# Sums of squares made ahead of the last residual, a root that takes the last group, and halves of h by twos in a decoder trunk

## The chip, the cores and the metric

One Trainium2 chip, one of its cores. The metric is the device time of the whole kernel in microseconds. Before the change the median of three runs is 2096.26 us (2095.01 to 2097.05).

## The reference, cut to what matters

```python
def rms_norm(x, gain):
    xf = x.astype(jnp.float32)
    y = xf * lax.rsqrt(jnp.mean(xf * xf, axis=-1, keepdims=True) + EPS)
    return (y * gain.astype(jnp.float32)).astype(x.dtype)

def modulate(h, shift, scale):
    return h * (1.0 + scale[:, None, :]) + shift[:, None, :]

    for l in range(DEPTH):                      # 2 layers
        mod = cond @ w_mod[l] + b_mod[l]
        sh1, sc1, g1, sh2, sc2, g2 = jnp.split(mod, N_MOD, axis=-1)
        h = modulate(rms_norm(x, norm_gain[l, 0]), sh1, sc1)
        ...                                     # y: attention (layer 0), pooling mixer (layer 1)
        x = x + g1[:, None, :] * y
        h = modulate(rms_norm(x, norm_gain[l, 1]), sh2, sc2)
        x = x + g2[:, None, :] * conv_ffn(h, w_up[l], conv_w[l], conv_b[l], w_down[l])
    return rms_norm(x, final_gain)
```

256 tokens, 2048 channels, all in float32. There are five norms: 0 ahead of the attention, 1 ahead of the MLP of layer 0, 2 ahead of the pooling mixer, 3 ahead of the MLP of layer 1, and 4, the last one.

## The kernel before, in words

Every engine runs a program of its own, written out by hand; semaphores order them, and the order of the calls in a program is the order on that engine. SyncE's queue loads the weights in units of 512 x 512 into four buffers `raw`. ScalarE (ACT) copies each half of a unit to `w_hi`, rounded to float32r, and VectorE (DVE) makes the rest, `w_lo`, the raw half less `w_hi` (both are `split`; L1032 is ScalarE's helper, L1372 VectorE's line). The activations are split the same way, `h_hi` and `h_lo`, and TensorE (PE) makes three products for each pair of tiles (L636 to L638 for transposed outputs, L664 to L666 for outputs by token). GpSimd's queue loads the weights of the modulation, which VectorE multiplies and sums (L1386) between its other steps.

The residual stream `x_tok` holds the tokens on partitions, as two blocks `a` of 128 tokens by 2048 channels, in four column groups of 512. The last product ahead of a norm ends one column group after the other. For each, `residual` (for the pooling mixer `pool_residual`) on VectorE multiplies the two PSUM banks by the gate row (L1476, L1786) and adds them to `x_tok` (L1480, L1790), and `squares` on ScalarE squares the group and sums it by the engine's accumulator into `ssq[:, n, a, cg]`. The accumulator's read is an instruction of its own in the trace.

At a boundary (norms 1, 2 and 3), behind the last residual:

- `norm_stats` (VectorE): the sum over the four groups (L1410), times 1/D plus epsilon (L1411).
- `root` (ScalarE): one square root for both token blocks. All lines of ScalarE appear as L1032, that of its helper.
- `norm_rstd` (VectorE): the reciprocal (L1416).
- `normalized(n, c)`: group `c` of `x_tok` times the reciprocal, block 0 on VectorE (L1433), block 1 on ScalarE. Groups 0 and 1 come at once, 2 and 3 behind the first four tiles.
- `transposes` (PE, L740): each group becomes four tiles of 128 channels by 256 tokens in PSUM, 16 tiles in all.
- `modulate`: for each tile t, VectorE's `scaled` (the scale step, L1451) applies gain, scale and shift from PSUM to `tmpn`, ScalarE copies it to `h_hi`, and VectorE's `h_rest` (the rest, L1458) makes `h_lo`. The tiles go in fours; at norms 1 and 3 splits of weight units stand behind the first and the second four, and the next split behind the last; at norm 2 a split stands behind the first four, and splits with copies of a product (`pool_evict`) behind the second and the third.

Within four tiles VectorE's order is scale step 0, scale step 1, rest 0, scale step 2, rest 1, scale step 3, rest 2, rest 3. PE's products take `h` by pairs of tiles: a half unit waits for the rests of both of its tiles. At norm 2 PE also makes gate rows, which ScalarE copies (`gate_copy`) around its squares, and the third of these copies stands ahead of its root; a product with the pooling matrix there waits for the scale steps of the first 12 tiles (`pool_tokens`), whose PSUM banks it takes over. At norm 3 the residuals of groups 2 and 3 stand one behind the other in VectorE's program. At norm 4 only the reciprocal and the outputs follow (L1809).

Of the kernel before, what the change touches and what calls it, by code (L numbers as in the profile page):

```python
# [34 lines left out]
def decoder_trunk(nc, x, c, w_mod, b_mod, norm_gain, w_attn_in, b_forget, w_attn_out, w_pool,  # L35
# [7 lines left out]
    QT = SEQ // P  # L43
# [28 lines left out]
    with ExitStack() as ctx:  # L72
# [957 lines left out]
        def _(act):  # L1030
            def A(o, i, f, **kw):
                return nc.scalar.activation(o, i, f, **kw)  # L1032
# [30 lines left out]

            def root(n):
                act.wait_ge(ms_ready, n + 1)
                A(nrm[:, n, 2, :], nrm[:, n, 1, :], ACT.Sqrt).then_inc(rt_ready, 1)

            def sqrt_table():
                A(scrap[:, :], ones[:, 0:1], ACT.Sqrt)
# [283 lines left out]
        def _(dve):  # L1353
# [3 lines left out]
            def step(ins):  # L1357

                ins.then_inc(dve_step, 1)
                steps[0] += 1  # L1360
                dve.wait_ge(dve_step, steps[0])
# [44 lines left out]

            def norm_stats(n):

                dve.wait_ge(sq_ready, 8 * n + 8)
                step(V.reduce_sum(nrm[:, n, 0, :], ssq[:, n, :, :], AX_X))  # L1410
                V.tensor_scalar(nrm[:, n, 1, :], nrm[:, n, 0, :], 1.0 / D, EPS, ALU.mult, ALU.add).then_inc(ms_ready, 1)  # L1411

            def norm_rstd(n):

                dve.wait_ge(rt_ready, n + 1)
                V.reciprocal(nrm[:, n, 3, :], nrm[:, n, 2, :]).then_inc(rn_ready, 1)  # L1416
                dve.wait_ge(rn_ready, n + 1)

# [41 lines left out]

            def modulate(n, tiles):

                for t in tiles:
                    scaled(n, t)
                    if t > tiles[0]:
                        h_rest(n, t - 1)
                h_rest(n, tiles[-1])

            def residual(g, used, slot, row, col, gates, before):

# [151 lines left out]
            for pos in range(POS0, 64):  # L1622
                if pos == 26:
                    dve.wait_ge(f_dve, 3)
                attention_steps(pos)
                if mod_sum_at(pos) is not None:
                    mod_bias(mod_sum_at(pos), 0, mod_sum_at(pos))
                for ch, j in mod_at(pos):
                    piece(ch, j, (ch + 1) % 2)
                if START - 3 <= pos + 2 < 65:  # L1630
                    split((pos + 2) // 4, (pos + 2) % 4)
                attention_ends(pos)
                if pos < START:
                    part_add(pos)
                n = pos - 48
                if n == 15:
                    norm_gain_vec(1)
                if n in (6, 7, 11, 15):
                    cg = {6: 0, 7: 1, 11: 2, 15: 3}[n]
                    residual(G_OUT + cg, 2 * (pos + 1), cg % 2, grow_out, 512 * cg, cg + 1, 2 * cg if cg else None)  # L1640

            def conv_taps(l, dst, first_tile, slot, c0):
# [15 lines left out]
            def mlp(l):  # L1658
                q, g, gi = QUAD_FFN[l], G_FFN[l], 11 * l
                ch = 44  # L1660
                gates, before = 4 * l + 4, 32 * l + 8

                def chunk_pieces(quad, j):
                    for c, p in MLP_AT[mlp_step(quad, j)] if l == 0 else ():
                        piece(c, p, (c + 1) % 2)

                def chunk_bias(quad, j):
                    c = MLP_SUM.get(mlp_step(quad, j)) if l == 0 else None
                    if c is not None and c < 24:
                        gate_row(c)  # L1670
                    elif c is not None:
                        mod_bias(c, c // CHUNKS, c % CHUNKS)

                for g0, n in BLOCKS:
                    last_block = n == 3

                    def up_pair(i):
                        for half in range(2):
                            for ks in range(4):
                                j = 4 * half + ks  # L1680
                                first = isinstance(i, int) and i == g0 == 0
                                if first and j == 1:
                                    split(q + 2 * i, j + 2)
                                if l == 0:
                                    chunk_pieces(q + 2 * i, j)
                                elif g0 == 0 and j in (1, 2, 5, 6):
                                    p0 = 2 * (1, 2, 5, 6).index(j)
                                    for p in (p0, p0 + 1):
                                        piece(i + ch, p, 0)
                                if not (first and j < 2):  # L1690
                                    split(q + 2 * i, j + 2)
                                if l == 0:
                                    chunk_bias(q + 2 * i, j)
                                if ks == 3:
                                    conv_taps(l, (ya, yg)[half], 4 * i + (4 * g0 + FT * half), half,
                                              8 * i + (8 * (gi + g0) + 4 * half))
                        for b in range(2):
                            dve.wait_ge(silu_done, 2 * i + (2 * (gi + g0) + b + 1))
                            dve.wait_ge((bank0_free, bank1_free)[b], g + 2 * i + 1)
                            V.tensor_tensor(yg[:, 2 * b:2 * b + 2, :], yg[:, 2 * b:2 * b + 2, :],  # L1700
                                            ya[:, 2 * b:2 * b + 2, :], ALU.mult).then_inc(gg_ready, 1)
                        for b in range(2):
                            dve.wait_ge(ghi_ready, 2 * i + (2 * (gi + g0) + b + 1))
                            V.tensor_tensor(g_lo[:, ds(4 * i + 2 * b, 2), :], yg[:, 2 * b:2 * b + 2, :],
                                            g_hi[:, ds(4 * i + 2 * b, 2), :].bitcast(F32),
                                            ALU.subtract).then_inc(glo_ready, 1)
                        if l == 1 and g0 == 0:
                            gate_row(i + ch)

                    if l == 0 or g0 == 0:  # L1710
                        for i in range(n):
                            up_pair(i)
                    else:
                        with dve.Fori(0, n) as i:
                            up_pair(i)
                    q += 2 * n
                    g += 2 * n
                    if g0 == 0:
                        dve.wait_ge(mod_ready, 24 * (l + 1))
                    if not last_block:  # L1720
                        for i in range(2):
                            for j in range(8):
                                chunk_pieces(q + 2 * i, j)
                                split(q + 2 * i, j + 2)
                                chunk_bias(q + 2 * i, j)
                                if j % 4 == 3:
                                    residual(g + 2 * i + j // 4, 8 * q + 16 * i + 2 * j + 2, j // 4, grow_mlp,
                                             1024 * i + 512 * (j // 4), gates, 4 * i + (before + 2 * (j // 4)))
                        q += 4
                        g += 4  # L1730
                        before += 8
                    else:
                        for u in range(12):
                            chunk_pieces(q, u)
                            if l == 0 and u == 8:
                                dve.wait_ge(mod_ready, 24 + 12)
                                V.tensor_tensor(gps[:, :], mods[:, 96 + G1:96 + G1 + KT], prm[:, PSC:PSC + KT],
                                                ALU.mult).then_inc(gps_ready, 1)
                                norm_gain_vec(2)
                            if u < 11 and 4 * q + u + 2 < UNITS:  # L1740
                                split(q + (u + 2) // 4, (u + 2) % 4)
                            chunk_bias(q, u)
                            if u % 3 == 2:
                                cg = u // 3
                                residual(g + cg, 8 * q + 2 * u + 2, cg % 2, grow_mlp, 512 * cg, gates, before + 2 * cg)

            def boundary(n, second, third):
                norm_stats(n)
                norm_rstd(n)
                normalized(n, 0)  # L1750
                normalized(n, 1)
# [44 lines left out]
            pool_residual(1)  # L1796
            pool_evict(3)
            pool_residual(2)
            pool_residual(3)
            boundary(3, (QUAD_FFN[1], 1), (QUAD_FFN[1], 2))  # L1800
            mlp(1)

            norm_stats(4)
            norm_rstd(4)
            for b in range(8):
                cg, a = b // 2, b % 2
# [27 lines left out]
```

## Time and profile before

| what | value |
|---|---|
| median of three runs | 2096.26 us (2095.01 to 2097.05) |
| the profiled execution | span 2094.6 us, 36723 instructions; the page gives no other time of it |
| PE busy | 2030.2 us (97%) |
| VectorE busy | 1631.6 us (78%) |
| ScalarE busy | 1012.0 us (48%) |
| GpSimd busy | 308.1 us (15%) |
| the chain that ended last | PE 86%, DVE 6%, issue 3%, ACT 2%, DMA 2% |

The span runs from the first to the last instruction. Busy time is an average over all stages; what a step is worth is read where it stands, from the timeline: start, duration, engine, line, operation, output and inputs, count, and in brackets the idle time ahead and the engine that ended it.

### The profile page before, as it was taken

Reading aid. Unit: us, or ns where it says so; the run is one execution under the profiler, and the core shown is the slowest. Engines: PE = TensorE matmul, PEld = TensorE weight load, DVE = VectorE, ACT = ScalarE, POOL = GpSimd, SP = SyncE. Lnnn points to the kernel's source line nnn.
Section 4 is the critical chain, followed back from the end, with each engine's and each line's share of the span. In section 5 each row is a group of like instructions: output and inputs, shape, how many; then the busy total and the mean of one; then the engine's idle time right before and its main releaser. Section 6 shows DMA issues by size and latency. Waiting matters only on the chain.

```text
span 2094.6 us, 36723 instructions
## 1 busy us (share of the span) xinstructions
PE 2030.2 (97%) x13730; PEld 1876.4 (90%) x13730; DVE 1631.6 (78%) x2277; ACT 1012.0 (48%) x1347; POOL 308.1 (15%) x459
## 2 busy tenths in 40 slices
PE   3999999998999999999999999899999999999998
PEld 3888989888999889999899987799988999889986
DVE  5786898987899988898989977888765565556565
ACT  4323675545555444554445455554443454434453
POOL 3232342220111221121122100011000000000000
PEclk8999999999999999999999999999999999999999
DMA  9999899884889999888998874487655555565552
GB/s 360 355 356 329 299 336 331 298 308 173 303 313 317 333 349 338 297 308 310 363 326 322 314 268 140 141 298 279 239 190 188 185 185 184 182 200 165 197 181 101
DMA packets 235842, 558.28 MB, mean 267 GB/s; under 512 B 14024, under 2 KB 15032, under 8 KB 235192
## 3 DMA queue, kind: packets, MB, share of 16 engines
q1 hardware_dynamic: 180408, 355.03, 49.1%
q0 software_dynamic: 55296, 201.35, 26.7%
q8 instruction: 94, 1.54, 0.3%
q14 instruction: 44, 0.36, 0.1%
HBM read 554.23 MB, written 2.10 MB: 266 GB/s over the span
## 4 chain that ended last, share of the span: by engine, by line
PE 86%; DVE 6%; issue 3%; ACT 2%; DMA 2%; POOL 0%; DVEq 0%; ACTq 0%; POOLq 0%
PE ps L636 16%; PE ps L638 16%; PE ps L637 16%; PE ps L664 10%; PE ps L666 10%; PE ps L665 10%; PE ps L684 3%; DVE w_lo L1372 2%; DVE macc L1386 1%; PE ps L681 1%; PE ps L702 1%; DMA mraw<-in_w_mod 1%; ACT w_hi L1032 1%; ACT work L1032 1%; DMA early<-in_w_mod 1%
## 5 line engine op out<-in xcount | busy, mean ns | idle before, releaser
L1032 ACT ACTIVATE w_hi<-raw 128x1024 fp32r<-128x1024 f32 x640 | 666.1, 1056 | 769.3 <-PE ps L638 483.5
L1372 DVE TENSOR_TENSOR w_lo<-raw,w_hi 128x1024 fp32r<-128x1024 f32 x640 | 766.8, 1225 | 339.9 <-ACT w_hi L1032 339.3
L636 PE MATMUL ps<-h_hi,w_hi 128*128 128x256 f32 x3200 | 913.7, 286 | 1.4 <-DVE w_lo L1372 1.2
L638 PE MATMUL ps<-h_hi,w_lo 128*128 128x256 f32 x3200 | 906.7, 283 | 0.0
L637 PE MATMUL ps<-h_lo,w_hi 128*128 128x256 f32 x3200 | 906.7, 283 | 0.0
L636 PEld LDWEIGHTS ps<-h_hi,w_hi 128*128 128x128 f32 x3200 | 615.7, 192 | 4.9 <-issue 4.7
L637 PEld LDWEIGHTS ps<-h_lo,w_hi 128*128 128x128 f32 x3200 | 615.8, 192 | 2.1 <-issue 1.9
L638 PEld LDWEIGHTS ps<-h_hi,w_lo 128*128 128x128 f32 x3200 | 615.4, 192 | 0.0
L1386 DVE SCALAR_TENSOR_TENSOR macc<-mraw,cond,macc 128x512 f32<-128x512 f32 x620 | 427.8, 746 | 52.7 <-DMA mraw<-in_w_mod 44.4
L521 POOL DMA_DIRECT2D mraw<-in_w_mod x358 | 258.7, 723 | 1176.5 <-DVE macc L1386 868.4
L664 PE MATMUL ps<-w_hi,g_hi 128*128 128x512 f32 x832 | 326.1, 392 | 1.5 <-DVE w_lo L1372 1.5
L666 PE MATMUL ps<-w_hi,g_lo 128*128 128x512 f32 x832 | 323.9, 389 | 0.0
L665 PE MATMUL ps<-w_lo,g_hi 128*128 128x512 f32 x832 | 323.8, 389 | 0.0
L664 PEld LDWEIGHTS ps<-w_hi,g_hi 128*128 128x128 f32 x832 | 156.2, 188 | 34.4 <-issue 2.6
L666 PEld LDWEIGHTS ps<-w_hi,g_lo 128*128 128x128 f32 x832 | 156.2, 188 | 32.9
L665 PEld LDWEIGHTS ps<-w_lo,g_hi 128*128 128x128 f32 x832 | 156.2, 188 | 31.9 <-issue 0.2
L1650 DVE SCALAR_TENSOR_TENSOR work<-ps,prm,work 128x255 f32<-128x255 f32 (+1 forms) x352 | 141.0, 473 | 0.0
L1032 ACT ACTIVATE macc<-mraw,cond 128x512 f32<-128x512 f32 x96 | 63.8, 712 | 53.4 <-DMA mraw<-in_w_mod 53.2
L1032 ACT ACTIVATE work<-ps,prm 128x256 f32<-128x256 f32 x176 | 84.2, 558 | 0.0
L1032 ACT ACTIVATE work<-work 128x512 f32<-128x512 f32 (+1 forms) x68 | 40.4, 595 | 71.3 <-DVE work L1650 48.3
L684 PE MATMUL ps<-work,raw 128*128 128x256 f32 x256 | 58.8, 392 | 5.2 <-DMA raw<-in_w_attn_in 5.2
L684 PEld LDWEIGHTS ps<-work,raw 128*128 128x128 f32 x256 | 50.4, 198 | 12.8 <-issue 5.2
(164 smaller groups left out, 1139.0 us busy)
## 6 DMA issues: line engine op xcount, KB each, us to landing
mraw<-in_w_mod POOLq DMA_DIRECT2D x358, 512.0 KB, 6.5
raw<-in_w_up SPq DMA_DIRECT2D x176, 1024.0 KB, 5.3
raw<-in_w_down SPq DMA_DIRECT2D x88, 1024.0 KB, 5.9
raw<-in_w_attn_in SPq DMA_DIRECT2D x48, 1024.0 KB, 8.7
raw<-in_w_attn_out SPq DMA_DIRECT2D x16, 1024.0 KB, 7.3
work<-in_w_mod POOLq DMA_DIRECT2D x12, 512.0 KB, 8.7
early<-in_w_mod POOLq DMA_DIRECT2D x8, 512.0 KB, 12.6
raw<-in_w_pool SPq DMA_DIRECT2D x4, 1024.0 KB, 5.4
```

Source lines behind the costliest of these rows:

```text
L521: pool.dma_start(slot, w_mod[l, 256 * j:256 * j + 256, ds(512 * c_l, 512)] .rearrange("(k p) n -> p k n", p=P)).then_inc(landed, 16)
L636: mm(o, wh, ah, start=st, stop=False, skip_group_check=True)
L637: mm(o, wh, al, start=False, stop=False, skip_group_check=True)
L638: i = mm(o, wl, ah, start=False, stop=last_half and kk == 1, skip_group_check=True)
L664: mm(o, ah, w_hi[:, s, kk, :], start=st, stop=False)
L665: mm(o, ah, w_lo[:, s, kk, :], start=False, stop=False)
L666: i = mm(o, al, w_hi[:, s, kk, :], start=False, stop=sp_)
L684: i = mm(bank_tile(slot, t), w[:, t * P:(t + 1) * P], xnT[:, k, :], start=st and t % 2 == 0, stop=sp_, skip_group_check=True)
L1032: return nc.scalar.activation(o, i, f, **kw)
L1372: V.tensor_tensor(w_lo[:, s, :, :], raw[:, j % 4, h * 1024:(h + 1) * 1024].rearrange("p (k n) -> p k n", k=2), w_hi[:, s, :, :].bitcast(F3 ...
L1386: V.scalar_tensor_tensor(macc[:, a, kk, :], mod_slot(c_all, j)[:, kk, :], cond[:, k:k + 1], macc[:, a, kk, :], ALU.mult, ALU.add).then_inc ...
L1650: i = V.scalar_tensor_tensor(dst[:, t, sh:SEQ], bank_tile(slot, t)[:, 0:SEQ - sh], prm[:, ds(first_tile + CWcol(l, tap) + t, 1)], dst[:, t ...
```

## The change

`root` now waits for all squares, and takes the sum of squares of the last column group itself: for each token block one square root of ssq[3]/D plus a bias per partition. The bias is what `norm_stats` makes, which now sums three groups only, waits for six of the eight squares, and is called ahead of the last residual: in the output projection (norm 1), in both MLPs (norms 2 and 4) and between the third and the fourth `pool_residual` (norm 3). `norm_rstd` waits for two roots. `modulate` on VectorE takes the tiles by twos: two scale steps, then both rests.

```diff
             def root(n):
                 act.wait_ge(ms_ready, n + 1)
-                A(nrm[:, n, 2, :], nrm[:, n, 1, :], ACT.Sqrt).then_inc(rt_ready, 1)
+                act.wait_ge(sq_ready, 8 * n + 8)
+                for a in range(QT):
+                    A(nrm[:, n, 2, a:a + 1], ssq[:, n, a, 3:4], ACT.Sqrt, scale=1.0 / D,
+                      bias=nrm[:, n, 1, a:a + 1]).then_inc(rt_ready, 1)
...
             def norm_stats(n):
 
-                dve.wait_ge(sq_ready, 8 * n + 8)
-                step(V.reduce_sum(nrm[:, n, 0, :], ssq[:, n, :, :], AX_X))
+                dve.wait_ge(sq_ready, 8 * n + 6)
+                step(V.reduce_sum(nrm[:, n, 0, :], ssq[:, n, :, 0:3], AX_X))
                 V.tensor_scalar(nrm[:, n, 1, :], nrm[:, n, 0, :], 1.0 / D, EPS, ALU.mult, ALU.add).then_inc(ms_ready, 1)
 
             def norm_rstd(n):
 
-                dve.wait_ge(rt_ready, n + 1)
+                dve.wait_ge(rt_ready, 2 * n + 2)
...
             def modulate(n, tiles):
 
-                for t in tiles:
+                for t in tiles[::2]:
                     scaled(n, t)
-                    if t > tiles[0]:
-                        h_rest(n, t - 1)
-                h_rest(n, tiles[-1])
+                    scaled(n, t + 1)
+                    h_rest(n, t)
+                    h_rest(n, t + 1)
...
+                    if cg == 3:
+                        norm_stats(1)
                     residual(G_OUT + cg, 2 * (pos + 1), cg % 2, grow_out, 512 * cg, cg + 1, 2 * cg if cg else None)
...
+                            if u == 11:
+                                norm_stats(2 * l + 2)
                             if u % 3 == 2:
                                 cg = u // 3
                                 residual(g + cg, 8 * q + 2 * u + 2, cg % 2, grow_mlp, 512 * cg, gates, before + 2 * cg)
...
             def boundary(n, second, third):
-                norm_stats(n)
                 norm_rstd(n)
...
             pool_residual(2)
+            norm_stats(3)
             pool_residual(3)
...
-            norm_stats(4)
             norm_rstd(4)
```

The lines of the changed kernel are 3 to 6 higher than those of the kernel before (L1410 is L1413, L1786 is L1792), so the order is shown of each apart. First VectorE between the pooling mixer and norm 3, before: products (`work`) and adds (`x_tok`) of the third and the fourth residual, then sum, mean and reciprocal (`nrm`).

```order
L1786 TENSOR_TENSOR work<-ps,work 128x512 x2
L1790 TENSOR_TENSOR x_tok<-x_tok,work 128x512 x2
L1786 TENSOR_TENSOR work<-ps,work 128x512 x2
L1790 TENSOR_TENSOR x_tok<-x_tok,work 128x512 x2
L1410 TENSOR_REDUCE nrm<-ssq 128x2
L1411 TENSOR_SCALAR nrm<-nrm 128x2
L1416 RECIPROCAL nrm<-nrm 128x2
```

The same place in the changed kernel.

```order
L1792 TENSOR_TENSOR work<-ps,work 128x512 x2
L1796 TENSOR_TENSOR x_tok<-x_tok,work 128x512 x2
L1413 TENSOR_REDUCE nrm<-ssq 128x2
L1414 TENSOR_SCALAR nrm<-nrm 128x2
L1792 TENSOR_TENSOR work<-ps,work 128x512 x2
L1796 TENSOR_TENSOR x_tok<-x_tok,work 128x512 x2
L1419 RECIPROCAL nrm<-nrm 128x2
```

Sum and mean have moved ahead of the fourth residual, behind which only the reciprocal is left. Next VectorE over tiles 4 to 7 and the split behind them, at norms 1 and 3, before (scale steps write `work`, rests write `h_lo`).

```order
L1451 TENSOR_SCALAR work<-ps,amul,mods 128x256 x2
L1458 TENSOR_TENSOR h_lo<-work,h_hi 128x256
L1451 TENSOR_SCALAR work<-ps,amul,mods 128x256
L1458 TENSOR_TENSOR h_lo<-work,h_hi 128x256
L1451 TENSOR_SCALAR work<-ps,amul,mods 128x256
L1458 TENSOR_TENSOR h_lo<-work,h_hi 128x256 x2
L1372 TENSOR_TENSOR w_lo<-raw,w_hi 128x1024 x2
```

The same four tiles in the changed kernel.

```order
L1454 TENSOR_SCALAR work<-ps,amul,mods 128x256 x2
L1461 TENSOR_TENSOR h_lo<-work,h_hi 128x256 x2
L1454 TENSOR_SCALAR work<-ps,amul,mods 128x256 x2
L1461 TENSOR_TENSOR h_lo<-work,h_hi 128x256 x2
L1375 TENSOR_TENSOR w_lo<-raw,w_hi 128x1024 x2
```

The third scale step has moved behind the second tile's rest. Last ScalarE at norm 1, from the squares of the last group to the first copies of `h_hi`.

```order
 L1032 ACTIVATE work,ssq<-x_tok 128x512 x2
-L1032 ACTIVATE nrm<-nrm 128x2
+L1032 ACTIVATE nrm<-ssq,nrm 128x1 x2
 L1032 ACTIVATE work<-x_tok,nrm 128x512 x2
 L1032 ACTIVATE h_hi<-work 128x256 x3
```

One root of two columns has become two of one column, which read `ssq` as well as `nrm`; no load of a table has come in.

## Rows read from the trace of the kernel before

**Rows 1.** Timeline, PE: stops around norm 1, norm 2 and norm 3.

```profile
497.61 3.65 PE L740 MATMUL ps<-ident,work 128*128 128x128 f32 x16 [5.08 <-ACT work L1032]
501.29 0.55 PE L636 MATMUL ps<-h_hi,w_hi 128*128 128x256 f32 x1
...
521.65 0.36 PE L636 MATMUL ps<-h_hi,w_hi 128*128 128x256 f32 x1
...
1279.82 2.05 PE L740 MATMUL ps<-ident,work 128*128 128x128 f32 x16 [1.91 <-DVE work L1433]
1283.05 0.47 PE L664 MATMUL ps<-w_hi,h_hi 128*128 128x512 f32 x1 [1.19 <-DVE h_lo L1458]
...
1297.71 0.67 PE L1005 MATMUL ps<-work,pmat 128*128 128x512 f32 x1 [0.81 <-DVE work L1451]
...
1348.31 0.35 PE L636 MATMUL ps<-h_hi,w_hi 128*128 128x256 f32 x1 [0.42 <-DVE w_lo L1372]
```

**Rows 2.** Timeline, VectorE: the splits behind the last tiles of norm 1.

```profile
520.28 4.63 DVE L1372 TENSOR_TENSOR w_lo<-raw,w_hi 128x1024 fp32r<-128x1024 f32 x4 [0.46 <-ACT w_hi L1032]
```

**Rows 3.** Timeline, both engines: last accumulator read, root, reciprocal, first normalized groups, norm 1.

```profile
495.69 0.19 ACT L1032 ACTIVATION_READ_ACCUMULATOR work<-x_tok 128x1 f32 x1
...
496.30 0.20 ACT L1032 ACTIVATE nrm<-nrm 128x2 f32<-128x2 f32 x1 [0.43 <-DVE nrm L1411]
496.54 0.17 DVE L1416 RECIPROCAL nrm<-nrm 128x2 f32<-128x2 f32 x1 [0.27 <-ACT nrm L1032]
496.74 1.33 ACT L1032 ACTIVATE work<-x_tok,nrm 128x512 f32<-128x512 f32 x2 [0.23 <-DVE nrm L1416]
```

**Rows 4.** Groups by line, ScalarE: squares, and copies with a scale per partition.

```profile
L1032 ACT ACTIVATE work<-x_tok 128x512 f32<-128x512 f32 x32 | 19.9, 622 | 49.4 <-DVE x_tok L1480 46.7 <-DVE x_tok L1790 2.7
...
L1032 ACT ACTIVATE work<-x_tok,nrm 128x512 f32<-128x512 f32 x12 | 8.3, 711 | 0.7 <-DVE nrm L1416 0.7
```

**Rows 5.** Timeline, ScalarE at norm 2: third gate row and root.

```profile
1277.88 0.58 ACT L1032 ACTIVATE work<-ps 128x512 f32<-128x512 f32 x1
1278.41 0.20 ACT L1032 ACTIVATE nrm<-nrm 128x2 f32<-128x2 f32 x1
```

**Rows 6.** Timeline, both engines ahead of norm 3: third and fourth residual, third group's read.

```profile
1317.87 1.28 DVE L1790 TENSOR_TENSOR x_tok<-x_tok,work 128x512 f32<-128x512 f32 x2
...
1319.28 1.29 DVE L1786 TENSOR_TENSOR work<-ps,work 128x512 f32<-128x512 f32 x2
1319.73 0.19 ACT L1032 ACTIVATION_READ_ACCUMULATOR work<-x_tok 128x1 f32 x1
```

**Rows 7.** Timeline, VectorE, then ScalarE: tiles 4 to 7 of norm 1.

```profile
505.95 0.99 DVE L1451 TENSOR_SCALAR work<-ps,amul,mods 128x256 f32<-128x256 f32 x2
507.04 0.42 DVE L1458 TENSOR_TENSOR h_lo<-work,h_hi 128x256 fp32r<-128x256 f32 x1
507.38 0.54 DVE L1451 TENSOR_SCALAR work<-ps,amul,mods 128x256 f32<-128x256 f32 x1
...
508.17 0.54 DVE L1451 TENSOR_SCALAR work<-ps,amul,mods 128x256 f32<-128x256 f32 x1
...
506.52 0.87 ACT L1032 ACTIVATE h_hi<-work 128x256 fp32r<-128x256 f32 x2 [1.93 <-DVE work L1451]
...
508.74 0.42 ACT L1032 ACTIVATE h_hi<-work 128x256 fp32r<-128x256 f32 x1 [0.37 <-DVE work L1451]
509.07 1.99 ACT L1032 ACTIVATE w_hi<-raw 128x1024 fp32r<-128x1024 f32 x2
```

**Rows 8.** Timeline, ScalarE: third tile's half and the split of norm 1.

```profile
500.74 0.42 ACT L1032 ACTIVATE h_hi<-work 128x256 fp32r<-128x256 f32 x1 [0.56 <-DVE work L1451]
...
502.60 1.99 ACT L1032 ACTIVATE w_hi<-raw 128x1024 fp32r<-128x1024 f32 x2
```

**Rows 9.** Busy time by stretch at norms 1 and 2: each engine, PEclk, DMA share, GB/s.

```profile
497.00:502.00 5.00, 4.36 (x19) 4.01 (x20) 3.62 (x9) 3.17 (x8) 0.00 (x0) 0.50 0.00 0
...
1280.00:1283.00 3.00, 1.87 (x16) 1.50 (x14) 2.41 (x6) 1.99 (x6) 0.00 (x0) 1.00 0.00 0
```

## The prediction

> **What bounds the kernel now.** I read the page first: PE is busy for nearly all of the span, as the table above has it, so a change among the small steps of norms can only count where PE stands still. So I went to the timeline at the three boundaries (norms 1, 2 and 3) and to the end (norm 4), looked for PE's waits, and followed each back. PE has 5.08 us without work ahead of the transposes of norm 1, 1.91 us ahead of those of norm 2 [rows 1], and norm 3 is like norm 1. These are the stretches in which the squares, the root and the first two normalized groups are made, so time saved there reaches PE.
>
> What comes behind the transposes differs. At norm 1 the 16 transposes end at 497.61 + 3.65 = 501.26, and the first product starts at 501.29: PE did not wait for any half of h. It then runs without a break for 20 us, and its next stop is at 521.65 [rows 1], for the w_lo that starts at 520.28 and itself stood 0.46 us for ScalarE's w_hi [rows 2]. So from 497 to 520 the bound is the relay of VectorE and ScalarE over the 16 tiles and two splits, and PE runs ahead of it. Norm 3 ends in the same way: PE waits 0.42 us for w_lo at 1348.31. At norm 2 PE does wait for halves: 1.19 us at 1283.05 for the rest of tile 1, and 0.81 us at 1297.71 for a scaled tile, the last of the third four [rows 1].
>
> **Part 1: the root takes the last group.** Before, the last accumulator read ends at 495.69 + 0.19 = 495.88, and the reciprocal starts at 496.54: 0.66 us, in which VectorE's sum and its mean with epsilon stand between two hand-overs [rows 3]. The change takes these two out and puts in a second root and a bias operand. No row shows a square root with an operand per partition. The nearest: a 128x512 Square takes 622 ns, a 128x512 Copy with a scale per partition 711 ns [rows 4], so such an operand costs 0.09 us, and a root some 0.20 + 0.09 = 0.29 us. Two of those Copies take 1.33 us where one takes 0.71 [rows 3, 4], so the second starts 0.09 us before the first ends, and two roots take about 0.49 us. ScalarE's wait for its own accumulator read and the hand-over to VectorE are some 0.03 and 0.04 us (the latter from 496.30 + 0.20 to 496.54). New chain: 0.03 + 0.49 + 0.04 = 0.56, where 0.66 was; the gain is 0.10 us. If the bias were free, two roots would take 0.31 and the gain 0.28; if ScalarE's wait for itself cost the whole 0.43 us that it stood idle for VectorE, the chain would be 0.96 and the loss 0.30. I take 0.10, because the operand's price is a row of the same engine.
>
> At norms 1, 3 and 4 that is the chain: -0.10 each. At norm 2 it isn't: between the squares and the root ScalarE copies a gate row from 1277.88, and its root starts at 1278.41 [rows 5], right behind that copy. VectorE's two steps were hidden under it, so nothing is saved, and the pair of roots costs 0.49 in place of 0.20: +0.29 us. Norm 0 lies beside the first weights (its reciprocal stands behind a VectorE product whose data land late) and counts nothing.
>
> **Part 2: the sum is made ahead of the last residual.** At norms 1, 2 and 4 VectorE waits some us for PE before that residual, and the squares of the third group were made far earlier, so the early sum is free. At norm 3 it isn't. There the last two residuals follow at once: the adds of the third start at 1317.87, the products of the fourth at 1319.28, and ScalarE's squares of the third group end only at 1319.73 + 0.19 = 1319.92 [rows 6]. VectorE now stands until then with the fourth residual queued behind: sum at about 1319.94, 0.02 behind; the mean one small step later, about 1320.14 (such a step lasts 0.17, and the next waits for its end); the product some 0.09 behind the mean, since VectorE's steps start about 0.08 before the end of the one ahead (a rest lasts 0.42 us, the scale step behind it starts 0.34 later [rows 7]): 1320.23 in place of 1319.28, +0.95 us. The residual feeds the last squares and with them the whole boundary; nothing covers it, since PE has ended and waits.
>
> **Part 3: the halves by twos.** The instructions are the same; only VectorE's order changes. I follow tiles 4 to 7 from their first scale step at 505.95 [rows 7]. Before: the pair of scale steps, the rest of the first at +1.09 (507.04), the third scale step at +1.43, the rest of the second, the fourth scale step at +2.22 (508.17), its h_hi at 508.74. Now the rest of the second stands before the third scale step, and it needs the second h_hi: ScalarE's pair runs from 506.52 for 0.87, to +1.44, and a rest starts 0.10 behind (506.52 + 0.42 to 507.04): +1.55. The third scale step follows 0.34 behind it (507.04 to 507.38), at +1.88, the fourth 0.46 later at +2.34, in place of +2.22: **+0.12 us** for four tiles. ScalarE's split follows the fourth h_hi at once (509.07), and the next four tiles follow the split, so each four pass the 0.12 on.
>
> In the first four more is lost: there ScalarE runs without idle time from the third h_hi (500.74) over two normalized groups and the fourth h_hi to the split at 502.60 [rows 8]. The third scale step moves from +1.43 to +1.88, and all of that goes on: **+0.45 us**. What is gained is that tile 1's rest is ready 0.35 us earlier; PE can use it only at norm 2, where the next wait takes it back.
>
> Norms 1 and 3: 0.45 + 3 x 0.12 = +0.81 us each. Norm 2: PE's last wait is for the fourth scale step of the third four, 0.45 + 0.12 + 0.12 = +0.69 us; from there on it has work until norm 3.
>
> **The sum.** Norm 1: 0.81 - 0.10 = +0.71. Norm 2: 0.69 + 0.29 = +0.98. Norm 3: 0.95 + 0.81 - 0.10 = +1.66. Norm 4: -0.10. Together **+3.25 us** on the span of the profiled execution, 2094.6, the only time of it that the page gives. The runs' median, 2096.26, lies 1.7 us above that span, and I add the sum to it: **2099.5 us**. With the bias free it is 4 x 0.18 less, +2.6; with ScalarE's wait for itself at the dear end, 0.40 more at three norms, +4.5. About 0.2%, 4.2 us, is what a measurement of this kernel can tell from no change, so the likeliest is a small loss that measures as no change; alone, that case spans 2098.4 to 2100.6 with the runs' scatter.
>
> **Rivals.**
> (a) *ScalarE's wait for its own accumulator decides.* If that wait is over 0.33 us, rather than the 0.03 assumed, the saved hand-overs are given back threefold and the sum passes 4.2; at 0.43 it is +4.5, 2100.8 us, slower. For it: no row shows ScalarE waiting for an accumulator read of its own. Against it: the 0.43 us for which the root waited before [rows 3] held two VectorE steps and two hand-overs, so one hand-over is a small part of them. 0.08.
> (b) *TensorE's clock falls at norm 2.* PE's transposes there take 2.05 us for 16, at norm 1 3.65 us [rows 1]: the granted clock was 1.00 there (2.4 GHz) and 0.50 (1.2 GHz) at norm 1 [rows 9], after 1.91 and 5.08 us of idleness. Norm 2's idle stretch becomes 2.2 us. If that is enough, the four transposes that the first scale step needs take (3.65 - 2.05) x 4/16 = 0.40 us longer; PE's later waits at norm 2 are for the relay and hide the rest: +3.7, 2099.9 us. The Trainium skill, TensorE: Matmul & The Clock Gate (What's actually happening), has idleness as the cause of the lower clock and calls the moment of the change run-variable; the two boundaries agree with the former, no run here shows the latter. 0.08.
> (c) *The pairs pay.* If the end of a boundary were PE's after all, part 3 would cost nothing and norm 2 would keep its 0.35 us: -0.10 + 0.29 - 0.35 + 0.85 - 0.10 = +0.6, 2096.9 us. For it: PE's wait at 1283.05 is for the very rest that comes earlier. Against it: PE's stops at 521.65 and 1348.31, both for w_lo, behind the relay. 0.10.
> (d) *A true gain* needs over 4.2 us, while the four chains from accumulator to reciprocal hold 4 x 0.66 = 2.6 us in all. 0.04, for what I do not see.
>
> **How the numbers follow.** The forecast has 0.70; its end and the scatter of about 1 us put a seventh of it over the 4.2 us. Slower: 0.10 of it, 0.08 of (a), 0.02 of (b): 0.20. Faster: 0.04. Same: 0.76. The range takes in (a), (b) and nearly (c), with the scatter at the upper end: 2096.8 to 2101.6.
>
> **What the changed profile would show.** At norm 3 a wait of about 0.8 us of VectorE for ScalarE ahead of the sum, and the fourth residual some 1 us behind the third. At all norms two roots of about 0.29 us, 0.2 us apart, and 0.56 us from the last accumulator read to the reciprocal at norms 1, 3 and 4. From a four's first scale step to its fourth h_hi 2.91 us in place of 2.79. PE's stop ahead of the w_lo of norm 1 grows from about 0.3 us to about 1.1 us. I am wrong if that stop does not grow, if the fourth residual is not late, or if a table load stands ahead of a root.

## The result, and the profile after

The changed kernel takes 2098.14 us (median of 20 runs, 2096.16 to 2101.09), the kernel before 2095.20 us in 20 runs (2093.16 to 2097.05). The ratio is 1.0015, 95% interval [1.0009, 1.0021]: about 3 us slower, below the 0.2% that one measurement tells from no change, but told apart by this many runs. The forecast was +3.25 us.

The two profiled executions do not show that by their spans, 2094.4 us after and 2094.6 before. The profile of the changed kernel is of its fastest run, 2096.16 us.

Single executions scatter by 4 to 5 us in both kernels, and the time follows the mean granted clock of TensorE: the seven runs of the changed kernel at 0.994 take 2096.20 to 2097.98 us, the four at 0.991 2100.22 to 2101.09. At equal clock the shift stays: at 0.994 the changed kernel averages 2096.88 us, and the kernel before 2094.19 in its ten such runs beside e1 below.

In the profiles much of the scatter lies ahead of norm 1: the last residual ahead of norm 1 starts at 489.85 us in this profile and at 492.62 in the other, and among the profiles of the runs below anywhere from 489.94 to 493.17. The clock goes with that too: from 60 to 80 us it is 0.91 in the three profiles where this residual starts latest (before, e4 and e5, 492.62 to 493.17) and 1.00 in the other five (489.85 to 491.38). So the time is read from the stages that the change touches.

The first view is the timeline of PE in the changed kernel, its stops around norms 1, 2 and 3; in brackets the idle time ahead and what ended it.

```profile
494.78 3.65 PE L740 MATMUL ps<-ident,work 128*128 128x128 f32 x16 [4.96 <-ACT work L1032]
498.13 0.55 PE L636 MATMUL ps<-h_hi,w_hi 128*128 128x256 f32 x1
...
519.63 0.35 PE L636 MATMUL ps<-h_hi,w_hi 128*128 128x256 f32 x1 [1.09 <-DVE w_lo L1375]
...
1277.25 2.05 PE L740 MATMUL ps<-ident,work 128*128 128x128 f32 x16 [2.13 <-DVE work L1436]
1280.14 0.47 PE L664 MATMUL ps<-w_hi,h_hi 128*128 128x512 f32 x1 [0.84 <-DVE h_lo L1461]
1287.82 0.47 PE L664 MATMUL ps<-w_hi,h_hi 128*128 128x512 f32 x1 [1.07 <-DVE h_lo L1461]
1295.81 1.10 PE L1005 MATMUL ps<-work,pmat 128*128 128x512 f32 x2 [1.43 <-DVE work L1454]
...
1323.27 3.65 PE L740 MATMUL ps<-ident,work 128*128 128x128 f32 x16 [5.98 <-ACT work L1032]
...
1348.12 0.36 PE L636 MATMUL ps<-h_hi,w_hi 128*128 128x256 f32 x1 [1.38 <-DVE w_lo L1375]
```

Two stops of the kernel before that [rows 1] do not show, the second one at norm 2 and the one ahead of the transposes of norm 3:

```profile
1290.32 0.47 PE L664 MATMUL ps<-w_hi,h_hi 128*128 128x512 f32 x1 [0.66 <-DVE h_lo L1458]
...
1324.27 3.64 PE L740 MATMUL ps<-ident,work 128*128 128x128 f32 x16 [5.08 <-ACT work L1032]
```

Against the kernel before, the waits have moved to later places. Ahead of the transposes of norm 1 the wait is 0.12 shorter (4.96 for 5.08), ahead of those of norm 3 0.90 longer (5.98 for 5.08). At norm 2 the wait for tile 1 fell from 1.19 to 0.84 us, the next one rose from 0.66 to 1.07, and the one for the pooling product from 0.81 to 1.43. The stops for w_lo grew to 1.09 us at norm 1 and from 0.42 to 1.38 at norm 3.

To add this up I use four stages that hold in every kernel of this study. S1: from the products of the last residual ahead of norm 1 to the first read by ScalarE of the second half's products in the MLP, where PE is the bound again. S2: from the last residual ahead of norm 2 to the first product with the pooling matrix. S3: from there to the same read in the MLP of layer 1. S4: from the last residual to the first output step. (The expectations below end S1 and S3 at PE's restart behind a stop for w_lo; where there is such a stop, the differences between kernels are the same there to 0.02 us.)

| kernel | ratio to before, 95% interval | S1 | S2 | S3 | S4 | all four |
|---|---|---|---|---|---|---|
| before, us | 1 | 59.05 | 23.33 | 81.11 | 4.12 | 167.61 |
| changed | 1.0015 [1.0009, 1.0021] | +0.75 | +0.89 | +1.71 | -0.06 | +3.29 |
| e1_pairs_only | 1.0012 [1.0003, 1.0021] | +0.83 | +0.68 | +0.85 | +0.01 | +2.37 |
| e2_stats_only | 1.0010 [1.0001, 1.0019] | -0.04 | +0.21 | +0.91 | -0.06 | +1.02 |
| e3_sum3_late | 1.0012 [1.0003, 1.0021] | +0.77 | +0.89 | +0.76 | -0.05 | +2.37 |
| e4_fours | 0.9986 [0.9977, 0.9995] | -0.43 | -1.29 | -1.56 | 0.00 | -3.28 |
| e5_threes | 0.9989 [0.9980, 0.9998] | -0.57 | -1.41 | -1.53 | +0.01 | -3.50 |
| e6_threes_roots | 0.9983 [0.9974, 0.9992] | -1.39 | -1.32 | -1.87 | -0.06 | -4.64 |

The stages give +3.29 us for the change, the runs about +3.1 (0.0015 of 2095.2). Each kernel's stages are read from one execution; for every kernel their sum lies within the interval that its runs give. Now its parts, in the changed kernel. First the pair of roots, both engines, at norm 1 and, with the third gate row's copy ahead of it, at norm 2.

```profile
492.92 0.19 ACT L1032 ACTIVATION_READ_ACCUMULATOR work<-x_tok 128x1 f32 x1
493.20 0.48 ACT L1032 ACTIVATE nrm<-ssq,nrm 128x1 f32<-128x1 f32 x2
493.71 0.17 DVE L1419 RECIPROCAL nrm<-nrm 128x2 f32<-128x2 f32 x1 [1.37 <-ACT nrm L1032]
...
1275.09 0.58 ACT L1032 ACTIVATE work<-ps 128x512 f32<-128x512 f32 x1
1275.57 0.47 ACT L1032 ACTIVATE nrm<-ssq,nrm 128x1 f32<-128x1 f32 x2
1276.07 0.17 DVE L1419 RECIPROCAL nrm<-nrm 128x2 f32<-128x2 f32 x1 [1.99 <-ACT nrm L1032]
```

From the end of the accumulator's read (493.11) to the reciprocal: 0.60 us, where [rows 3] give 0.66. ScalarE waits 0.09 us for its own read (493.11 to 493.20) and the two roots take 0.48. At norm 2 the reciprocal stands 0.98 us behind the start of the copy; before, the root at 1278.41 [rows 5] with 0.20 us and the hand-over put it at 1278.64, 0.76 behind the copy's start. So the root is a gain of 0.06 us at three norms and a loss of 0.22 at one.

Next the early sum at norm 3, both engines: the third residual's adds, the third group's last read, sum, mean, the fourth residual.

```profile
1315.96 1.28 DVE L1796 TENSOR_TENSOR x_tok<-x_tok,work 128x512 f32<-128x512 f32 x2
1317.82 0.18 ACT L1032 ACTIVATION_READ_ACCUMULATOR work<-x_tok 128x1 f32 x1
1318.04 0.16 DVE L1413 TENSOR_REDUCE nrm<-ssq 128x2 f32<-128x6 f32 x1 [0.80 <-ACT work L1032]
1318.23 0.17 DVE L1414 TENSOR_SCALAR nrm<-nrm 128x2 f32<-128x2 f32 x1
1318.34 1.29 DVE L1792 TENSOR_TENSOR work<-ps,work 128x512 f32<-128x512 f32 x2
```

VectorE stands for 0.80 us and the fourth residual's products start 2.38 us behind the third's adds, where [rows 6] have 1319.28 - 1317.87 = 1.41: +0.97 us, with PE idle.

Last the tiles of norm 1 by twos: tiles 4 to 7 on VectorE, then on ScalarE, then, for the first four, VectorE's first scale step and ScalarE's third tile and split.

```profile
503.57 0.99 DVE L1454 TENSOR_SCALAR work<-ps,amul,mods 128x256 f32<-128x256 f32 x2
...
505.46 0.99 DVE L1454 TENSOR_SCALAR work<-ps,amul,mods 128x256 f32<-128x256 f32 x2
...
504.14 0.87 ACT L1032 ACTIVATE h_hi<-work 128x256 fp32r<-128x256 f32 x2 [1.93 <-DVE work L1454]
506.03 0.87 ACT L1032 ACTIVATE h_hi<-work 128x256 fp32r<-128x256 f32 x2 [1.01 <-DVE work L1454]
506.81 1.99 ACT L1032 ACTIVATE w_hi<-raw 128x1024 fp32r<-128x1024 f32 x2
...
495.90 0.99 DVE L1454 TENSOR_SCALAR work<-ps,amul,mods 128x256 f32<-128x256 f32 x2 [1.11 <-PE ps L740]
498.36 0.42 ACT L1032 ACTIVATE h_hi<-work 128x256 fp32r<-128x256 f32 x1 [1.02 <-DVE work L1454]
...
500.22 2.00 ACT L1032 ACTIVATE w_hi<-raw 128x1024 fp32r<-128x1024 f32 x2
```

The third scale step starts 1.89 us behind the first (505.46 - 503.57), where it was 1.43, and the split's w_hi 3.24 us behind it, where [rows 7] have 509.07 - 505.95 = 3.12: +0.12 us for each four. In the first four, from the third h_hi to the split, ScalarE takes 1.86 us as before [rows 8]; the h_hi itself is late by 0.45: it stands 2.46 us behind the first scale step (498.36 - 495.90), where it stood 2.01 (500.74 - 498.73). The first scale step of norm 1 in the kernel before:

```profile
498.73 0.99 DVE L1451 TENSOR_SCALAR work<-ps,amul,mods 128x256 f32<-128x256 f32 x2 [1.11 <-PE ps L740]
```

### The profile page after: what moved, and what is told of

Its sections match the earlier page's. It is cut to its first block, busy times and chain, and to the rows that moved or that the text cites. A ratio compares the mean times of both kernels' runs of the same rounds, so it can differ in the third digit from the quotient of the medians.

```text
span 2094.4 us, 36733 instructions
## 1 busy us (share of the span) xinstructions
PE 2026.5 (97%) x13730; PEld 1874.0 (89%) x13730; DVE 1632.9 (78%) x2277; ACT 1013.1 (48%) x1352; POOL 308.2 (15%) x459
## 4 chain that ended last, share of the span: by engine, by line
PE 90%; DVE 4%; ACT 2%; issue 2%; DMA 1%; POOL 0%; DVEq 0%; ACTq 0%; POOLq 0%
PE ps L636 18%; PE ps L638 17%; PE ps L637 17%; PE ps L664 10%; PE ps L666 10%; PE ps L665 10%; PE ps L684 3%; PE ps L702 1%; PE ps L681 1%; DVE w_lo L1375 1%; DVE macc L1389 1%; ACT work L1032 1%; DMA early<-in_w_mod 1%; DMA raw<-in_w_attn_in 1%; ACT w_hi L1032 1%
```

## The experiments

Two theories stood against each other. Mine: the relay of VectorE and ScalarE over tiles and splits sets the end of a boundary, so the order by twos costs 0.12 us for each four and 0.45 in the first, and the early sum of norm 3 holds up the residual behind it. The rival: the order by twos pays, since PE gets its first halves earlier, and the early sum is free. e1 to e4 ran on one chip beside one set of runs of the kernel before, e5 and e6 on one beside another.

**e1_pairs_only**, the kernel before with one edit:

```diff
 def modulate(n, tiles):
-    for t in tiles:
-        scaled(n, t)
-        if t > tiles[0]:
-            h_rest(n, t - 1)
-    h_rest(n, tiles[-1])
+    for t in tiles[::2]:
+        scaled(n, t)
+        scaled(n, t + 1)
+        h_rest(n, t)
+        h_rest(n, t + 1)
```

> The kernel before with the halves of h by twos alone; sum and root as before. Four stages are measured in every trace: S1 from the products of the last residual ahead of norm 1 to PE's first product behind its stop for w_lo (29.03 us before, 29.78 changed), S2 from the last residual ahead of norm 2 to the first product with the pooling matrix (23.33, 24.22), S3 from there to PE's restart behind the second stop for w_lo in the MLP of layer 1 (56.85, 58.56), S4 from the last residual to the first output step (4.12, 4.06). My theory (each four tiles pass 0.12 us on, the first four 0.45): S1 +0.8, S2 +0.7, S3 +0.8, S4 0.0 against before, in all +2.3 us, ratio 1.0011. Rival (the pairs pay, since PE gets tile 1 earlier): S1 and S3 no longer than before, S2 0.35 shorter, ratio at most 1.000.

Measured: 2097.58 us against 2094.71, stages +0.83, +0.68, +0.85, +0.01, in all +2.37: my theory's numbers. PE's waits at norm 1 (its stop) and at norm 2, from its timeline in this run:

```profile
520.08 0.35 PE L636 MATMUL ps<-h_hi,w_hi 128*128 128x256 f32 x1 [1.09 <-DVE w_lo L1372]
...
1280.94 0.77 PE L664 MATMUL ps<-w_hi,h_hi 128*128 128x512 f32 x1 [0.41 <-DVE h_lo L1458]
...
1296.62 1.10 PE L1005 MATMUL ps<-work,pmat 128*128 128x512 f32 x2 [1.37 <-DVE work L1451]
```

Both halves of the story are here: PE does get tile 1 sooner, its first product stands 2.89 us behind the first transpose (1280.94 - 1278.05) in place of 3.23 [rows 1], and it pays for it at the last wait for the relay, 1.37 us in place of 0.81. The 0.41 us is not to be set against the 1.19 of [rows 1]: TensorE's clock fell to 0.50 within the transposes of norm 2 in this run, they take 2.48 us, and so less idle time is left behind them.

**e2_stats_only**, the changed kernel with the old order of tiles (the edit of e1 undone).

> The changed kernel with the tiles in the old order: early sum and pair of roots alone. My theory: S1 -0.1, S2 +0.2, S3 +0.85 (+0.95 for the fourth residual behind the early sum, -0.1 for the root), S4 -0.1 against before, in all +0.9 us, ratio 1.0004, and VectorE waits 0.8 us for ScalarE ahead of the early sum of norm 3. Rival (the early sum is free and the root saves two hand-overs): S3 -0.1 as well, S2 0.0, in all -0.3 us, ratio 0.9999.

Measured: 2097.18 us, stages -0.04, +0.21, +0.91, -0.06, in all +1.02. VectorE around the early sum of norm 3:

```profile
1315.73 1.28 DVE L1796 TENSOR_TENSOR x_tok<-x_tok,work 128x512 f32<-128x512 f32 x2
1317.82 0.16 DVE L1413 TENSOR_REDUCE nrm<-ssq 128x2 f32<-128x6 f32 x1 [0.80 <-ACT work L1032]
...
1318.12 1.29 DVE L1792 TENSOR_TENSOR work<-ps,work 128x512 f32<-128x512 f32 x2
```

The wait of 0.80 us and the late residual do not depend on the order of tiles. e1 and e2 together, 2.37 + 1.02, are 3.39 against 3.29 for both at once: the parts add, to 0.1 us. PE's stop for w_lo at norm 1 in this run:

```profile
519.38 0.36 PE L636 MATMUL ps<-h_hi,w_hi 128*128 128x256 f32 x1 [0.71 <-DVE w_lo L1375]
```

It is longer than before too, though S1 is not: products at full pace began 4.04 us behind the first transpose, in the kernel before 5.95. So the length of a stop holds what the clock gave PE as well, and only the stage tells what the relay costs.

**e3_sum3_late**, the changed kernel with one call moved:

```diff
-            norm_stats(3)
             pool_residual(3)
+            norm_stats(3)
```

> The changed kernel with one call moved: at norm 3 the sum of three groups stands behind the fourth residual again, where VectorE waits for ScalarE's squares anyway. My theory: the 0.95 us of the late residual go away and nothing else changes: S3 58.56 - 0.95 = 57.6, S1, S2 and S4 as in the changed kernel; +2.35 us against before, ratio 1.0011. Rival (the fourth residual is late for another reason, such as the pooling product): S3 stays within 0.2 us of 58.56, ratio 1.0015.

Measured: 2097.90 us; S3 is +0.76 against before, 0.95 less than in the changed kernel, the other stages are as there. To PE's restart S3 is 57.60 us (1297.44 to 1355.04), as expected. VectorE at the moved call:

```profile
1317.59 1.28 DVE L1796 TENSOR_TENSOR x_tok<-x_tok,work 128x512 f32<-128x512 f32 x2
1319.01 1.29 DVE L1792 TENSOR_TENSOR work<-ps,work 128x512 f32<-128x512 f32 x2
...
1321.41 0.15 DVE L1413 TENSOR_REDUCE nrm<-ssq 128x2 f32<-128x6 f32 x1
1321.60 0.17 DVE L1414 TENSOR_SCALAR nrm<-nrm 128x2 f32<-128x2 f32 x1
1322.86 0.17 DVE L1419 RECIPROCAL nrm<-nrm 128x2 f32<-128x2 f32 x1 [1.09 <-ACT nrm L1032]
```

The residual follows at 1.42 us again, and the sum is as early as it needs to be: it ends over 1 us ahead of the reciprocal. The 0.95 us were the place of the call and nothing else. The runs cannot tell 0.95 us: the ratios are 1.0012 here and 1.0015 for the change.

**e4_fours**, the kernel before with one edit, the opposite of the change in what it puts first:

```diff
 def modulate(n, tiles):
     for t in tiles:
         scaled(n, t)
-        if t > tiles[0]:
-            h_rest(n, t - 1)
-    h_rest(n, tiles[-1])
+    for t in tiles:
+        h_rest(n, t)
```

> The kernel before with the tiles by fours: four scale steps, then four rests. If the relay of VectorE and ScalarE over h_hi and the splits sets the end of a boundary, the fourth h_hi of each four comes 0.84 us earlier (0.55 in the first four), so PE's stops for w_lo at norms 1 and 3 go away (0.30, 0.42 and 0.27 us), while tile 1's rest comes 0.28 us later and PE's start with it: S1 0.0, S2 -0.4, S3 -0.4, S4 0.0, ratio 0.9996. Rival (early rests for PE are what counts, as the pairs assume): S1, S2 and S3 each get 0.3 to 0.9 us longer, the more the later the rests, ratio 1.0007.

Measured: 2091.85 us against 2094.71, ratio 0.9986 [0.9977, 0.9995]; stages -0.43, -1.29, -1.56, 0.00. The direction was mine against the rival's, the size was not: I had forecast -0.8 and found -3.28. VectorE and ScalarE on tiles 4 to 7 of norm 1, and PE's first product there and at norm 2:

```profile
505.98 1.90 DVE L1451 TENSOR_SCALAR work<-ps,amul,mods 128x256 f32<-128x256 f32 x4
507.79 1.42 DVE L1458 TENSOR_TENSOR h_lo<-work,h_hi 128x256 fp32r<-128x256 f32 x4
...
506.56 1.77 ACT L1032 ACTIVATE h_hi<-work 128x256 fp32r<-128x256 f32 x4 [1.93 <-DVE work L1451]
508.24 2.00 ACT L1032 ACTIVATE w_hi<-raw 128x1024 fp32r<-128x1024 f32 x2
...
502.11 0.55 PE L636 MATMUL ps<-h_hi,w_hi 128*128 128x256 f32 x1 [0.30 <-DVE h_lo L1458]
...
1282.46 0.47 PE L664 MATMUL ps<-w_hi,h_hi 128*128 128x512 f32 x1 [1.44 <-DVE h_lo L1458]
```

The split follows the first scale step by 2.26 us in place of 3.12. PE has no stop left behind its first products. At norm 2 both later waits, 0.66 and 0.81 us, are gone and the first is 0.25 longer: -1.22 of the -1.29. I had put that at -0.4, an error of adding up, since the relay's lead covers both waits. In S3 the two stops take a gap of 0.69 and 0.55 us between starts of products in the kernel before, where 0.12 is usual; that is 1.0 us. In this run PE also came to its full clock 1.1 us sooner behind the transposes: from its first product to the next transposes it took 5.92 us, before 6.53. So some 0.6 us of S3's -1.56 is the clock's and not the order's; the first product itself is 0.25 us later, and 0.2 us are not placed.

**e5_threes** and **e6_threes_roots** look for the better order. In the first and the second four: scale steps 0 to 2, rests 0 and 1, scale step 3, rests 2 and 3; in the other two the order of e4. e6 adds the changed kernel's sums and roots, with the sum of norm 3 late as in e3 and the roots of norm 2 ahead of the copy:

```diff
 def modulate(n, tiles):
-    for t in tiles:
-        scaled(n, t)
-        if t > tiles[0]:
-            h_rest(n, t - 1)
-    h_rest(n, tiles[-1])
+    early = 3 if tiles[0] < 8 else 4
+    for t in tiles[:early]:
+        scaled(n, t)
+    for t in tiles[:2]:
+        h_rest(n, t)
+    for t in tiles[early:]:
+        scaled(n, t)
+    for t in tiles[2:]:
+        h_rest(n, t)
...
 squares(n, 3)
+root(n)                # e6 alone
 if gates is not None:
     gate_copy(gates, 2)
-root(n)                # e6 alone
```

> The kernel before with another order of tiles: in the first and the second four, three scale steps, two rests, the last scale step, two rests; in the third and the fourth four, four scale steps and four rests. By the relay, the third scale step of the first four stands 0.51 us earlier and the fours gain as in the run by fours, so that PE is the bound; and the rest of tile 1 comes 0.18 us earlier than before, 0.46 us earlier than by fours, so that PE's waits of 0.30 us (norms 1 and 3) ahead of its first product by fours go away and that of norm 2 falls from 1.44 to about 1.0 us. Against before: S1 -0.7, S2 -1.5, S3 -1.9 us, S4 0, ratio 0.9981. Rival (the run by fours gained by something other than the relay's lead, such as the clock): no gain over it, S1 -0.4, S2 -1.3, S3 -1.6, ratio 0.9984.

> The order of tiles of the run by threes, with the early sum and the pair of roots of the changed kernel, but the sum of norm 3 behind the fourth residual, and at norm 2 the roots ahead of the third gate row's copy. My theory: the roots give 0.06 us at norms 1, 3 and 4 and, ahead of the copy, 0.05 at norm 2: S1 to S4 together 0.2 us less than by threes, which the ratio cannot tell (0.9980), but the distance from the last squares' read to the reciprocal can: 0.60 us at all four norms. Rival (the pair of roots costs as much as it saves wherever it stands): 0.66 us or more.

Measured: e5 2092.43 and e6 2092.05 us against 2095.14. e5's stages are -0.57, -1.41, -1.53: PE's wait for tile 1 fell as expected to 0.98 us at norm 2, and at norms 1 and 3 the trace shows none any more (the product still follows the rest of tile 1 by 0.26 us, 501.37 to 501.63, as it does in the kernel before, 501.03 to 501.29), but next to e4 this is 0.2 us in all, within what the clock does at norms 1 and 3 (below), and the ratios do not tell the two apart. So e5's own expectation is not shown, neither for nor against. In e6 the roots ahead of the copy at norm 2, ScalarE, from the last read to the first normalized group:

```profile
1272.69 0.19 ACT L1032 ACTIVATION_READ_ACCUMULATOR work<-x_tok 128x1 f32 x1
1272.97 0.48 ACT L1032 ACTIVATE nrm<-ssq,nrm 128x1 f32<-128x1 f32 x2
1273.36 0.57 ACT L1032 ACTIVATE work<-ps 128x512 f32<-128x512 f32 x1
1273.84 1.32 ACT L1032 ACTIVATE work<-x_tok,nrm 128x512 f32<-128x512 f32 x2
```

The reciprocals start 0.60 us behind the reads' ends at norms 1, 3 and 4 and 0.61 at norm 2 (1273.49), as expected. The gain of 0.05 us expected at norm 2 did not come: S2 is 0.09 us longer than in e5. The copy now stands behind the roots, and ScalarE's first normalized group waits for it until 1273.84, though VectorE's starts at 1273.69. So the place ahead of the copy takes back part of the 0.21 us that the pair costs at norm 2 in e2, and not all. Most of the 1.14 us that e6 gains over e5 is the clock's, as the last section shows.

## Why the prediction was right

The time, 2098.14 us, and the shift of about 3 us were as forecast (2099.5 on a median that later fell from 2096.26 to 2095.20 with more runs; +3.25). By its steps:

- *Norms 1 to 4*: forecast +0.71, +0.98, +1.66, -0.10, measured +0.75, +0.89, +1.71, -0.06. That the sums, 3.25 and 3.29, agree to 0.04 is in part luck: the error of -0.09 at norm 2 nearly cancels those of +0.04, +0.05 and +0.04.
- *The root*: forecast 0.56 us from read to reciprocal, measured 0.60. The pair was right (0.49 and 0.48), ScalarE's wait for its own read was 0.09 us and not 0.03. At norm 2 the loss was 0.22 and not 0.29: the mean is ready early now, and the first root starts 0.48 behind the copy's start in place of 0.53. So VectorE's two steps were not all hidden under the copy, as the prediction has it: the mean ended at 1278.37, and the root waited some 0.05 us for it. (With the bias free, 4 x 0.18 less is 2.53 and not 2.6.)
- *The early sum*: +0.95 forecast, +0.97 in the trace, 0.95 by e3.
- *Halves by twos*: +0.12 and +0.45, both as measured; e1 alone gives +0.83, +0.68, +0.85 for the +0.81, +0.69, +0.81 of the prediction.
- *A step that was wrong and cost nothing.* I read from [rows 1] that PE did not wait for a half of h at norm 1, because the transposes end at 501.26 by their row and the first product starts at 501.29. In the changed kernel that product starts 3.35 us behind the first transpose (498.13 - 494.78), before 3.68: it had waited 0.33 us for tile 1's rest, hidden behind the end that the profile gives the transposes. In both kernels the product starts 0.25 to 0.26 us behind the end of that rest. PE did get that time, part of it at the lower clock (its next transposes start 10.35 us behind the first ones, before 10.50), and lost it again at the stop for w_lo.

The rivals: (a) fell, ScalarE's wait for itself is 0.09 us, far under 0.33. (b) did not happen in the profile of the changed kernel: behind 2.13 us of idleness the 16 transposes of norm 2 still take 2.05 us. It did in two other profiles. In e1 they take 2.48 us behind 1.91 us of idleness, and in e3, whose code is that of the changed kernel up to there, 2.75 behind 2.12; there the granted clock is 0.50 (1.2 GHz) for the 3 us in the second row.

```profile
1278.88 2.75 PE L740 MATMUL ps<-ident,work 128*128 128x128 f32 x16 [2.12 <-DVE work L1436]
...
1280.38:1283.38 3.00, 2.85 (x10) 2.20 (x9) 2.34 (x6) 1.95 (x6) 0.00 (x0) 0.50 0.00 0
```

It cost nothing: S2 is +0.89 in e3 as in the changed kernel, and PE's next wait there is 0.28 us in place of 1.07, so PE's waits for the relay took it up. In both runs the clock fell behind the first four transposes; a fall ahead of them, for which (b) added 0.40 us, was not seen. The Trainium skill (TensorE: Matmul & The Clock Gate, What's actually happening) has idleness as the cause of the lower clock; norm 1 agrees, where 4.96 us of idleness put the transposes at 3.65. At norm 2 the same idleness gave either clock. (c) fell with e1, and its opposite, e4, was the gain. (d) did not come.

## What to carry to other kernels

Where two engines hand tiles to each other and PE runs ahead, put first what the other engine waits for (here the four scale steps that feed ScalarE), and the halves for PE last: the same instructions in another order were worth -2.9 us by fours and +2.9 by twos, as medians (11 runs each). An early call is only early if its inputs are there: look for the squares' end before moving a sum ahead of work that others need. And a step taken out between two hand-overs saves only what is not already hidden, less what its substitute adds: here 0.06 us of the 0.43 that the root had waited for VectorE.

## What was not expected

The clock's return behind a pause varied. At norms 1 and 3 the transposes start at the lower clock in every kernel (16 of them take 3.39 to 3.65 us), and the time from the first of them to products at full pace was between 3.65 and 6.05 us over 16 such boundaries, with no order by kernel. PEclk by stretch, two neighbours of equal code there but for the roots, e5 and then e6, from the first transpose of norm 1: 3.5 us, then 2 us.

```profile
498.14:501.64 3.50, 3.50 (x17) 3.28 (x17) 2.39 (x7) 2.19 (x5) 0.00 (x0) 0.50 0.02 5
501.64:503.64 2.00, 2.00 (x10) 2.00 (x10) 1.75 (x5) 1.91 (x4) 0.00 (x0) 0.50 0.00 0
```

```profile
494.87:498.37 3.50, 3.50 (x17) 3.28 (x17) 2.39 (x7) 2.20 (x5) 0.00 (x0) 0.52 0.00 0
498.37:500.37 2.00, 2.00 (x18) 2.00 (x18) 1.75 (x5) 1.91 (x4) 0.00 (x0) 1.00 0.04 8
```

In the second stretch e5 runs at 0.50 and issues 10 products on record, e6 at 1.00 and 18. Eight products at 0.12 us are 0.96 us, enough for S1's difference of 0.82 us between the two. In the kernel before and in the changed one PE stops for the relay behind this stretch, which can cover such a difference; in e5 and e6 it does not stop there.
